# Two swaps of order behind the last expert: transposes against a projection piece, hi parts against sums of squares

## The edit

On TensorE, the 16 transposes of the residual go ahead of the 12 matmuls of projection piece XP+1. On ScalarE, the eight hi parts of the transposed residual go ahead of the sums of squares and their roots. VectorE's order is as it was.

```diff
@@ -710,8 +710,8 @@
         last(XP + AHEAD)
+        norm_hi(5, Y8)
         norm(5)
-        norm_hi(5, Y8)
         for q in range(XP + AHEAD + 1, LPIECE[NL]):
             last(q)
@@ -1688,8 +1688,8 @@
             ins.then_inc(scat_mm, 1)
+        norm(5, Y8)
         last_rows_of(XP + 1, pT_hi[1][:, 1], pT_lo[1][:, 1], G, False, True)
-        norm(5, Y8)
         pe.wait_ge(nlo_done, KT * 6)
```

## The computation

```
def rms_norm(x, g):
    return x * lax.rsqrt(jnp.mean(x * x, axis=-1, keepdims=True) + EPS) * g
...
    h = h + moe_swiglu(rms_norm(h, norm_ffn[i]), ...)
    gate = jax.nn.sigmoid(jnp.einsum('bsd,de->bse', rms_norm(h, ple_norm[i]), ple_gate_w[i]))
    h = h + gate * jnp.einsum('bsk,kd->bsd', p[i], ple_proj[i])
```

## The kernel as it stood

| what | value |
|---|---|
| measured time, median of 3 (lowest to highest) | 1406.41 us (1406.41 to 1406.53) |
| span of the profiled execution | 1406.2 us |
| TensorE matmuls, busy share of the span | 96% |
| VectorE, busy share | 83% |
| ScalarE, busy share | 72% |
| share of TensorE in the chain that ended last | 91% |
| second projection piece begins on TensorE at | 1369.35 us |
| ScalarE, table load for the square root begins at (L463) | 1368.81 us |
| ScalarE, next gate piece's hi part begins behind the hi parts of h (L688) | 1375.95 us |

### One profiled run, no edit

One profiled execution on the slowest core, in us unless ns is written; L12 is line 12 of the kernel. 1 busy time (PEld: TensorE's weight loads), 2 busy tenths in 40 slices (PEclk: granted clock), 3 DMA queues, 4 the chain that ended last, 5 costly groups with the idle time before them and its releaser, 6 DMA issues.

```text
span 1406.2 us, 19165 instructions
## 1 busy us (share of the span) xinstructions
PE 1355.3 (96%) x6754; PEld 1142.0 (81%) x6754; DVE 1162.7 (83%) x1256; ACT 1013.4 (72%) x1190; POOL 48.5 (3%) x41
## 2 busy tenths in 40 slices
PE   7999999998799999999999999999999999989997
PEld 6878999987678878888887888888788788868876
DVE  6886555556689989999998998999899899979984
ACT  6757444446577887878888887888878888768874
POOL 3000000000120000000000000000000000000000
PEclk9999999999799999999999999999999999999999
DMA  9406843377189799989989999998998999999920
GB/s 353 150 1 232 322 180 120 120 273 261 43 300 376 295 396 394 397 319 396 394 322 396 394 359 356 395 394 316 395 394 330 393 394 396 395 333 383 364 89 30
DMA packets 177761, 427.24 MB, mean 304 GB/s; under 512 B 3888, under 2 KB 12720, under 8 KB 177584
## 3 DMA queue, kind: packets, MB, share of 16 engines
q1 hardware_dynamic: 173248, 412.10, 78.4%
q0 software_dynamic: 3024, 11.01, 2.0%
q10 hardware_dynamic: 1440, 3.48, 0.7%
HBM read 420.28 MB, written 6.29 MB: 303 GB/s over the span
## 4 chain that ended last, share of the span: by engine, by line
PE 91%; DVE 3%; ACT 3%; issue 1%; DMA 1%; SPq 0%; ACTq 0%; DVEq 0%
PE G L1268 18%; PE G L1270 17%; PE G L1269 17%; PE Y L1268 11%; PE Y L1270 11%; PE Y L1269 11%; PE G L1582 2%; PE G L1386 2%; DVE lo_ring L739 1%; ACT hi_ring L440 1%; PE Y L1398 1%; PE G L1419 1%; DVE xT_lo L769 1%; DMA ring<-in_w_in 0%; PE G L1504 0%
## 5 line engine op out<-in xcount | busy, mean ns | idle before, releaser
L739 DVE TENSOR_TENSOR lo_ring<-ring,hi_ring 128x1024 fp32r<-128x1024 f32 x692 | 838.5, 1226 | 160.3 <-ACT hi_ring L440 117.8
L440 ACT ACTIVATE hi_ring<-ring 128x1024 fp32r<-128x1024 f32 x692 | 731.2, 1061 | 258.0 <-PE G L1270 150.9
L1268 PE MATMUL G<-hi_ring,xT_hi 128*128 128x512 f32 x896 | 356.0, 397 | 10.4 <-DVE lo_ring L739 5.7
L1270 PE MATMUL G<-lo_ring,xT_hi 128*128 128x512 f32 x896 | 351.3, 392 | 0.0
L1269 PE MATMUL G<-hi_ring,xT_lo 128*128 128x512 f32 x896 | 350.6, 391 | 0.0
L1268 PE MATMUL Y<-hi_ring,mT_hi 128*128 128x512 f32 x568 | 223.9, 394 | 0.0
L1270 PE MATMUL Y<-lo_ring,mT_hi 128*128 128x512 f32 x568 | 221.4, 390 | 0.0
L1269 PE MATMUL Y<-hi_ring,mT_lo 128*128 128x512 f32 x568 | 221.1, 389 | 0.0
L1268 PEld LDWEIGHTS G<-hi_ring,xT_hi 128*128 128x128 f32 x896 | 169.4, 189 | 47.4 <-DVE lo_ring L739 8.6
L1270 PEld LDWEIGHTS G<-lo_ring,xT_hi 128*128 128x128 f32 x896 | 169.1, 189 | 36.3
L1269 PEld LDWEIGHTS G<-hi_ring,xT_lo 128*128 128x128 f32 x896 | 169.3, 189 | 33.8
(11 more groups left out here) (233 smaller groups left out, 970.2 us busy)
## 6 DMA issues: line engine op xcount, KB each, us to landing
ring<-in_moe_wg SPq DMA_DIRECT2D x56, 2048.0 KB, 10.5
ring<-in_moe_wu SPq DMA_DIRECT2D x56, 2048.0 KB, 11.3
ring<-in_moe_wd SPq DMA_DIRECT2D x56, 2048.0 KB, 11.5
ring<-in_ffn_wg SPq DMA_DIRECT2D x5, 2048.0 KB, 9.3
ring<-in_ffn_wu SPq DMA_DIRECT2D x5, 2048.0 KB, 9.8
ring<-in_ffn_wd SPq DMA_DIRECT2D x5, 2048.0 KB, 9.0
ring<-in_ple_gate_w SPq DMA_DIRECT2D x4, 2048.0 KB, 7.6
ring<-in_w_out SPq DMA_DIRECT2D x2, 2048.0 KB, 12.1
```

Source lines behind the costliest of these rows:

```text
L440: act.activation(hi_ring[:, n % AHEAD, :], where, ACT.Copy).then_inc(hi_done, 1)
L739: dve.tensor_tensor(lo_ring[:, n % AHEAD, :], where, hi_ring[:, n % AHEAD, :].bitcast(F32), ALU.subtract).then_inc(lo_done, 1)
L1268: pe.matmul(dst, s_hi, m_hi, start=start, stop=False, skip_group_check=True)
L1270: return pe.matmul(dst, s_hi, m_lo, start=False, stop=stop, skip_group_check=True)
```

## On the chip

New time over old: 0.998, so close to no change.

The kernel after takes 1402.84 us (median of 16 runs, 1401.38 to 1405.90) where the kernel before takes 1405.88 us (16 runs, 1404.29 to 1409.09): 3.04 us less by the medians, ratio 0.998 with a 95% interval of 0.9973 to 0.9986, which is 2.0 to 3.8 us less.

The account below looks back on a forecast made before the run. The prediction took TensorE to bound the kernel's end. Its terms, 1.6 + 1.6 to 1.9 = 3.4 us less, led to a forecast of 1403.0 us, range 1402.3 to 1405.0.

Parts of the forecast that it names:

- An earlier start, from both swaps together: Ahead of the gate: lo parts end near 1375.6 in place of 1377.2, so the first gate piece starts 1.6 us earlier.
- The clock, 1.6 to 1.9 us: In the gate's first matmuls: the slow stretch at granted clock 0.55 goes away, a gain of 1.6 to 1.9 us.
- The sum of 3.4 us: Whole gain at the kernel's end: 1.6 us of earlier start plus 1.6 to 1.9 us of clock.
- With so short a wait the clock should stay: Ahead of the gate: TensorE waits only about 0.3 us, so its clock does not fall.
- The rival, that the two new short waits for the residual lower the clock: Under transposes and projection: lower clock shrinks the gain to about 2 us, so 1404.4 us; no separate chance given.
- The late sums of squares stay off the path: In the gate: the delayed fifth piece's lo part is ready near 1381.3, before TensorE needs it at 1383.8.

## Review

### Why the prediction was right

The main cause: a projection piece of 12 matmuls now fills most of TensorE's wait ahead of the gate, and ScalarE's hi parts of the transposed residual no longer stand behind the sums of squares. The wait shrinks from 3.25 to 0.36 us, and that pays twice. All stretches here are counted from the first matmul that spreads the last expert's rows, just ahead of the changed code. The gate's first matmul comes 1.43 us sooner (8.27 us behind that matmul in place of 9.70), and the first ten or so gate matmuls no longer run at the lower clock, which is worth another 1.60 us. The start gains less than the wait loses, in part because TensorE now waits 0.47 and 0.54 us for the two halves of the residual ahead of the transposes. The last add into h comes 3.03 us sooner in the traces; the medians differ by 3.04 us (1405.88 to 1402.84 us).

- **An earlier start, from both swaps together: right, 1.43 us for the forecast 1.6 us.** The forecast had VectorE's lo parts of the residual, which TensorE waits for last, end near 1375.6 us on the clock of the trace before. Carried over by the 3.11 us between the traces, the first gate matmul came at 1375.80. It had the sums of squares and the projection piece each in the way of the hi parts, and they are: with TensorE's order alone changed the start stayed at 9.69 us, because ScalarE still did the sums first; with ScalarE's order alone it was 9.55 us, because the transposes still came behind the projection piece. Only with both did it come to 8.27 us.
- **The clock, 1.6 to 1.9 us: right at its lower figure, 1.60 us.** Its cause was shown by filling the wait of the kernel before with 14 matmuls by zeros: the first gate matmul came at 9.70 us as before, the granted clock stayed at 1.00 where it had been 0.56, and the end came 1.56 us sooner. The whole kernel took 1404.51 us, where the kernel before, run beside it, took 1406.20 us.
- **The sum of 3.4 us: 3.03 us measured.** The start was put 0.17 us too high, and the sum took the upper half of the clock's range, for whose 1.9 us the forecast gives no row.
- **"With so short a wait the clock should stay": right for the wait that came, 0.36 us, but the rule behind it is too simple.** The forecast reasoned by length: a wait of 1.14 us elsewhere had kept the clock (it stood at 1.00 in the 1.26 us behind it) and one of 3.25 us had lost it. The runs behave so at the ends (0.36 and 1.76 us kept it; 3.10 and 3.25 us lost it), but in between a wait of 2.78 us lost it and one of 2.87 us kept it. The former was in the kernel before with two matmuls by zeros put into its wait, the latter in the kernel after with 11 of the 12 projection matmuls left out: its last add came at 32.46 us, exactly as in the kernel after. With its one kept matmul moved ahead of the transposes the wait was 3.10 us and the last add came at 34.09 us.
- **The rival, that the two new short waits for the residual lower the clock: it did not come.** They were 0.47 and 0.54 us, and the clock stood at 1.00 from the first spreading matmul to the gate.
- **The late sums of squares stay off the path: right.** The weight piece that they delay is the gate's fourth (the forecast calls it the fifth). Its hi part began 11.45 us behind the first spreading matmul (1375.87 - 1364.42) and its lo part ended at 1378.17. TensorE came to that piece only at 1380.99, after the gate's first three pieces, so 2.8 us of slack were left.
- **The starting point.** The forecast of 1403.0 us was counted from 1406.41 us, the median of three runs; 16 runs put the kernel before at 1405.88 us. So it is partly luck that the time came within 0.2 us: a time before 0.5 us too high and a gain 0.4 us too large nearly cancelled.

### What to carry to other kernels

Where an engine waits for a chain through two others, look at what stands ahead of the chain on every engine in it: here moving one obstacle gained next to nothing at the start (9.69 and 9.55 us for 9.70), and moving both gained 1.43 us. If the engine that sets the end waits, look for work that is free to move into its wait, since on TensorE the wait can also cost clock afterwards; here that second price (1.60 us) was higher than the first (1.43 us). When the expected gain is smaller than the scatter of a kernel's runs (here 1404.29 to 1409.09 us), compare traces from a landmark just ahead of the change, and not by their spans.

### What the runs showed of the hardware

Around the gate's first matmuls the granted clock stood at one of two levels, 1.00 or 0.50: full speed or half, 2.4 or 1.2 GHz. At half speed matmuls start 0.43 us apart in place of 0.23 us. Busy time by stretch of the kernel before, from the gate's first matmul on (PE, PEld, DVE, ACT, POOL; then the clock, the DMA share and GB/s):

```profile
1377.23:1377.48 0.25, 0.25 (x1) 0.25 (x2) 0.25 (x1) 0.00 (x0) 0.00 (x0) 1.00 0.00 0
1377.48:1380.89 3.41, 3.41 (x9) 2.62 (x9) 0.96 (x3) 0.00 (x0) 0.00 (x0) 0.50 0.00 0
1380.89:1384.00 3.11, 3.11 (x15) 2.54 (x15) 1.03 (x1) 1.06 (x1) 0.00 (x0) 1.00 0.00 0
```

In these traces the price was all or nothing. Four of the eight have such a slow stretch, each of 3.41 us, and in them the way from the gate's first matmul to the last add into h took 25.77 to 25.83 us; in the four that kept full speed it took 24.19 to 24.23 us.

The moment of the fall isn't tied to the wait. In none of the four did the clock fall during the wait; it fell when TensorE was busy again. Behind the gate's first matmul this was 0.25 us in the kernel before, 0.21 us with ScalarE's order alone changed in it, 0.05 us with two zero matmuls put into its wait, and 1.31 us in the kernel after with 11 of the 12 projection matmuls left out and the kept one ahead of the transposes. Counted from the beginning of the wait it was 2.8 to 4.4 us. The Trainium skill ("TensorE: Matmul & The Clock Gate", Part 1: The HAM clock gate) states that the window in which activity is watched is free-running and does not start with the kernel's work. By that rule waits of nearly the same length can end differently, and these traces fit it: 2.78 us lost the clock and 2.87 us kept it. They don't prove it, since these two kernels also differ in what TensorE did just ahead of the wait: two zero matmuls behind 16 transposes in the one, a single projection matmul in the other. What was not tried is the same kernel profiled many times over; each of these readings is one execution, so how often a wait of about 3 us costs its 1.6 us stays open.
